# Expert gate and up products of the first layer: one 128-column weight block in place of two 64-column halves

**Profiler page.** The page is one execution under the profiler, slowest core; times in us unless marked ns, Lnnn a source line. Parts: engine busy times, 40 slices in busy tenths (PEclk is TensorE's granted clock), DMA queues, the critical chain, the costliest instruction groups (busy, mean ns, idle before and its releaser), DMA issues.

```text
span 3608.9 us, 71927 instructions
## 1 busy us (share of the span) xinstructions
PE 3372.9 (93%) x30572; PEld 2302.5 (64%) x30572; DVE 1174.2 (33%) x2567; ACT 707.2 (20%) x1346; POOL 116.6 (3%) x191
## 2 busy tenths in 40 slices
PE   7899999999999899999999989899999999999998
PEld 4456757678764776777677656667677564444544
DVE  1443415346625111111111453425274332222222
ACT  3313321122322000000001432320132201111111
POOL 0000100000000000000000000100000000000000
PEclk9999999999999999999999999999999999999999
DMA  5511120021035899999999401120212269999996
GB/s 226 227 47 59 34 82 13 30 71 46 14 128 220 344 358 352 356 366 373 353 364 365 167 12 62 52 82 13 87 39 76 109 267 416 416 417 419 416 414 289
DMA packets 101983, 738.34 MB, mean 205 GB/s; under 512 B 8272, under 2 KB 14672, under 8 KB 59744
## 3 DMA queue, kind: packets, MB, share of 16 engines
q1 hardware_dynamic: 90512, 692.54, 48.7%
q0 software_dynamic: 11216, 42.00, 4.0%
HBM read 710.34 MB, written 18.92 MB: 202 GB/s over the span
## 4 chain that ended last, share of the span: by engine, by line
PE 73%; DMA 14%; DVE 7%; issue 3%; ACT 3%; DVEq 0%; POOL 0%; SPq 0%; ACTq 0%; POOLq 0%
PE psum L664 14%; PE psum L1265 9%; PE psum L1256 8%; DMA ring<-in_w_e_gate 8%; PE psum L554 8%; PE psum L547 5%; PE psum L1297 5%; PE psum L1117 4%; PE psum L666 3%; DMA ring<-in_w_ada 2%; PE psum L1303 2%; DMA ring<-in_w_e_down 2%; PE psum L531 2%; PE psum L1313 2%; DVE work L2013 2%
## 5 line engine op out<-in xcount | busy, mean ns | idle before, releaser
L664 PE MATMUL psum<-HT,ring 128*128 128x256 f32 x2560 | 599.7, 388 | 13.4 <-DVEq L2266 5.3
L664 PEld LDWEIGHTS psum<-HT,ring 128*128 128x128 f32 x2560 | 488.0, 194 | 98.1 <-issue 21.6
L1265 PE MATMUL psum<-work,ring 128*64 128x96 f32 x11264 | 485.9, 247 | 43.4 <-issue 32.2
L1265 PEld LDWEIGHTS psum<-work,ring 128*64 128x64 f32 x11264 | 471.5, 137 | 59.9 <-issue 49.5
L1496 ACT ACTIVATE work<-psum,small 128x768 f32<-128x768 f32 (+4 forms) x208 | 146.1, 703 | 696.7 <-PE psum L1303 325.6
L554 PE MATMUL psum<-ring,HT 128*128 128x512 f32 (+1 forms) x768 | 276.0, 521 | 0.0
L1256 PE MATMUL psum<-ring,work 128*64 128x256 f32 x1024 | 243.9, 393 | 29.1 <-DMA ring<-in_w_e_gate 28.2
L1257 PE MATMUL psum<-ring,work 128*64 128x256 f32 (+1 forms) x1024 | 238.0, 372 | 0.0
L1499 ACT ACTIVATE work<-psum 128x256 f32<-128x256 f32 (+7 forms) x219 | 103.5, 473 | 652.8 <-PE psum L554 237.8
L1297 PE MATMUL psum<-ring,work 128*64 128x512 f32 x960 | 220.3, 598 | 9.9 <-DMA ring<-in_w_e_down 9.9
L554 PEld LDWEIGHTS psum<-ring,HT 128*128 128x128 f32 x768 | 145.8, 190 | 127.3 <-issue 120.5
(11 more groups left out here) (243 smaller groups left out, 3805.9 us busy)
## 6 DMA issues: line engine op xcount, KB each, us to landing
ring<-in_w_e_gate SPq DMA_DIRECT2D x64, 2048.0 KB, 11.8
ring<-in_w_e_up SPq DMA_DIRECT2D x48, 2048.0 KB, 12.7
ring<-in_w_e_down SPq DMA_DIRECT2D x48, 2048.0 KB, 10.6
ring<-in_w_ada SPq DMA_DIRECT2D x24, 2048.0 KB, 12.4
ring<-in_w_e_up SPq DMA_DIRECT2D x32, 1536.0 KB, 10.2
ring<-in_w_gate SPq DMA_DIRECT2D x16, 2048.0 KB, 8.1
HT<-in_w_e_up SPq DMA_DIRECT2D x16, 2048.0 KB, 23.0
ring<-in_w_e_gate SPq DMA_DIRECT2D x16, 1536.0 KB
```

The source lines that it names most:

```text
L664: pe.matmul(b[:, 0:256], w[:, k, d4 * P:(d4 + 1) * P], HT[:, k, off:off + 256], start=(k == 0), stop=(k == KD - 1))
L1265: ins = pe.matmul(b[lo:lo + 64, f * cap:(f + 1) * cap], w[:, k, c0:c0 + 64], e_xs[:, k, 0:cap], start=(k == 0), stop=(k == KD - 1))
```

**Timings so far.**

| | before |
|---|---|
| median of 3 runs | 3610.44 us (3601.64 to 3614.49) |
| profiled execution, span | 3608.9 us |
| TensorE products busy | 3372.9 us (93%), 30572 records |
| TensorE weight loads busy | 2302.5 us (64%), 30572 records |
| VectorE, ScalarE, GpSimd busy | 1174.2, 707.2, 116.6 us |
| HBM read, written | 710.34 MB, 18.92 MB |
| first and last start of the touched products | 1193.3 us and 1982.6 us |

**Computes.**

```python
D_MODEL, SEQ, CTX_LEN, N_EXPERTS, EC_CAPACITY, EXPERT_FF = 1024, 512, 256, 16, 2, 1408

def ec_moe(h, w_router, w_e_gate, w_e_up, w_e_down):
    b, t, d = h.shape
    cap = EC_CAPACITY * t // N_EXPERTS
    aff = jax.nn.softmax((h @ w_router).astype(jnp.float32), axis=-1)
    vals, idx = lax.top_k(jnp.swapaxes(aff, 1, 2), cap)
    xs = jax.vmap(lambda hb, ib: hb[ib])(h, idx)
    hid = jax.nn.silu(jnp.einsum('becd,edf->becf', xs, w_e_gate)) * jnp.einsum('becd,edf->becf', xs, w_e_up)
    ys = jnp.einsum('becf,efd->becd', hid, w_e_down) * vals[..., None].astype(h.dtype)
    return jax.vmap(lambda yb, ib: jnp.zeros((t, d), yb.dtype).at[ib.reshape(-1)].add(yb.reshape(-1, d)))(ys, idx)
```

**Change tried.** In the first layer's loop of `gate_up` the loop over two halves of 64 columns goes, and one product writes all 128 partitions.

```diff
                                 b = banks[(0, 2, 0)[g] + u]
                                 for k in range(KD):
-                                    for half in range(2):
-                                        lo, c0 = 64 * half, f * P + 64 * half
-                                        ins = pe.matmul(b[lo:lo + 64, f * cap:(f + 1) * cap], w[:, k, c0:c0 + 64], e_xs[:, k, 0:cap],
-                                                        start=(k == 0), stop=(k == KD - 1))
+                                    ins = pe.matmul(b[:, f * cap:(f + 1) * cap], w[:, k, f * P:(f + 1) * P], e_xs[:, k, 0:cap],
+                                                    start=(k == 0), stop=(k == KD - 1))
                             ins.then_inc(sems["gu"], 1)
```

**Forecast.** TensorE and weight transfers were taken to bound the first layer's expert loop almost together. Near-zero streaming change and -10 to -16 us of issue idle, with transfers allowing at most 30 us, gave about -10 us: 3600 us, between 3572 and 3650 us.

**Outcome.** Change in run time: +2.6%.

The changed kernel takes 3706.63 us (median of 4 runs, 3704.9 to 3710.8) against 3608.89 us before (median of 4, 3601.64 to 3614.49). The ratio is 1.0262, with a 95% interval of 1.024 to 1.0284: about 98 us slower, outside the predicted range of 3572 to 3650 us.

A forecast was written before the change was run, and what follows sets the result against it.

The forecast's parts named there:

- the pace of a full record: First layer's expert loop, changed products: 128 weight columns with 96 tokens take 82 to 92 ns, 164 to 184 ns a block.
- A term taken as near zero: Changed products' streaming over 2816 blocks: bounds of -25 us and +31 us, with the middle near zero.
- the better bound: Changed products: 82 ns a record, 164 ns a block, scaled from 256 moving columns with the load hidden; -25 us.
- That the two halves ran side by side: Products before the change: four records make a block in 173 ns, the mean record is 247 ns, so records overlap.
- The way to slower that the prediction named: Changed products: a full load no longer hides behind 96 columns; 220 ns a block, 132 us more, kernel at 3742 us.
- Idle time of issue: TensorE before the touched products: a third to half of 32.2 us idle removed as instructions halve, -10 to -16 us.
- That TensorE and the transfers bound this loop almost together: First layer's expert loop: DMA shares 0.96 and 0.97, TensorE busy about 94 of 100 us; at most about 30 us gain.

**Why the prediction was wrong.**

The forecast was 3600 us with a range up to 3650 us; the kernel took 3706.63 us, 98 us more than before.

**The cause.** A product with 128 stationary float32 columns and 96 moving tokens takes 113 ns a record, and that is the time of its weight load. In the changed kernel, a third more moving columns left the busy time of these products at 636.4 us against 636.3 us; 96 weight columns in place of 128, with the tokens unchanged, brought a record to 86 ns. Before, a block was made as halves of 64 columns that alternated between the two sides of the array, and products and loads for different sides overlap: a pair of records, one for each half, took 83 ns in steady running. That is what 96 tokens take to stream at 0.86 ns each, and the loads of 64 columns, 58 ns, hid under it. With all products of one half made before those of the other, a single record took the same 83 ns wherever its neighbours lay in its own half, and the kernel was 206 us slower with the same instructions in another order. So 83 ns of streaming for 128 columns gave way to 112 ns of load. Over whole stretches a block went from 4 x 43.1 = 173 ns to 2 x 113 = 226 ns, and 2816 blocks make the +150.4 us between the two pages.

**The step that failed: the pace of a full record.** The prediction put a block between 164 and 184 ns, from two rows of other products. The first divided a record of 256 moving columns, 218 ns, down to 96 columns. Its 82 ns of streaming was right, but it assumed that the load still hides, and a row in which streaming is the longer part can only say that the load takes at most 218 ns. The second took the row transposes, 128 weight columns and 96 moving in about 92 ns, for a load of the same size. They are not: their load records are 140 ns long, those of the changed products 192 ns, and the trace before already had 192 ns at its own 128 by 128 products. A term taken as near zero measured +150 us. Even the better bound had nothing to win: the kernel before already ran at 4 x 41.4 = 166 ns a block in its steady stretches, and the 173 ns differ from that by the ends of the stretches. That the two halves ran side by side was right, though a record of 247 ns does not show it: the full records, 275 ns long and 112 ns apart, overlap as well.

**The way to slower that the prediction named was the one taken.** It said that a load of 128 columns takes twice that of a half and no longer hides behind 96 tokens, 110 ns a record, +132 us, 3742 us in all. The pace was 113 ns and the busy time +150 us. It had the nearest row of all, float32 products of 128 by 128 at about 110 ns; what spoke against counting on it was that their own 128 moving columns, at 0.85 ns each, explain 109 ns as well. The trace before also had products of 64 weight columns with only 2 moving ones, halves alternating, at 26 to 29 ns a record: two half loads in 52 to 58 ns. That left open whether a full load takes as long as the pair or twice as long, and the changed kernel answers 113. The Trainium skill, "TensorE: Matmul & The Clock Gate", section "LDWEIGHTS (loading the stationary operand)", states a load in ns as its columns divided by 1.2; as an estimate that gives 107 ns for 128 columns, 80 ns for 96 and 53 ns for 64. The runs have 113, 86 and 58 ns, so the traces agree within about 10%, each about 5 ns above. By that rule the change had to lose. The Trainium skill, "TensorEngine Tiling (Array Packing)", "Key Properties", states that different tiles of the array can execute weight loads and products in parallel. The trace agrees: with 32 moving tokens in seven products of eight, two alternating records took about 60 ns, and a single one with its neighbours in the same half 58 ns.

**Idle time of issue.** The prediction took 10 to 16 us of the 32.2 us off, because half of the instructions go. All of it went, and with the waits for transfers the idle time before these products fell from 43.4 to 3.0 us; the term was too small, and its reason is not needed. With the halves made one after another the kernel kept all 11264 records and still had only 0.7 us of idle time by issue ahead of them. What goes with it is the pace: at a mean of 43 ns a record 32.2 us of idle time by issue, at 51 ns (halves one after another, 32 tokens) 4.2 us, at 67 ns (the same with 96 tokens) 0.7 us. That slower records leave the instructions time to arrive is the plain reading; no run varied the supply of instructions alone. This give-back, with 6.7 us less waiting before the down products, brings +150 us of busy time down to +103 us. The profiled executions differ by 97.2 us. The gate and up products of the second layer, which the change does not touch, were 7.2 us less busy, which would make up the missing 6 us; why they were is not shown.

**Transfers.** That TensorE and the transfers bound this loop almost together was right. With 96 weight columns a block still takes TensorE longer than before, 2 x 93 = 186 ns against 173 ns, but its idle time is gone: the touched stretch took 780.6 us against 789.3 us, at 358 to 369 GB/s and a DMA share of 0.96 to 0.98 in its stretches of 100 us. (Its kernel time, 3594.89 us, was 29 us under one run of the kernel before on its chip, 3623.47 us, but that run was itself 9 us above every other one, so the loop is the better measure.) How much a kernel with faster products would gain was not measured, since the clock fell in the one run that had them. The prediction weighed the transfers only on the side on which nothing happened: with slower products TensorE alone bounds, busy 99.7 of 100 us, and the transfers drop to 323 GB/s.

**What to carry to other kernels.**

Cost a product as the longer of its streaming and its weight load, and take the load from a row of the same kind of product (float32, no transpose) in which few columns move; a row in which many columns move shows only that the load is no longer than that. With 128 or fewer moving float32 columns (32, 96 and 128 were run) a full 128-column load is the pace here. Two 64-column halves that alternate between the sides of the array are quicker at 96, although they are twice the instructions, as long as neighbouring products really lie on different sides. Read such paces inside one uniform stretch: a mean over a whole line can mix two of them, as 67 ns did for 83 and 41. Idle time that looks like issue may be given back by any slower pace, so subtract it before judging what a slower product costs.

**What the runs showed of the hardware.**

- A load of 64, 96 and 128 float32 columns takes 58, 86 and 113 ns at the full clock, about 27 ns more for every 32 columns. The load records lengthen by the same steps: 137, 165 and 192 ns.
- The load follows TensorE's granted clock: with 32 moving columns behind full loads the clock went from 0.97 to 0.50 about 5 us into the loop, and the records in 5 us from 47 to 25. The kernel took 4264.52 us against 3706.63, 15% more, at a mean clock of 0.59 in the expert loop. Both other runs with 32 moving columns also lost clock in this loop: 0.66 to 0.85 over 100 us stretches with the halves alternating, and 0.91 and 0.89 in two of eight such stretches with the halves one after another. The runs with 96 or 128 moving columns are at 0.98 or more in every stretch of 100 us from 1200 to 1900 us. Each is one execution.
- Moving columns cost the same 0.85 to 0.86 ns each with 256 on the full array and with 96 on one half of it. Both halves stream at once: two alternating records with 96 columns take 83 ns together, as long as one alone.
